# The second mixer's projections in another order, with half of the row transposes inside the scan

**Profiler page.** How to read it: one execution, slowest core, us unless ns; L and a number is a source line. 1 busy time by engine, 2 the same in 40 slices (tenths; PEclk the granted TensorE clock), 3 DMA queues, 4 the chain that set the end, 5 groups by cost and what they waited for, 6 DMA issues and landing times.

```text
span 2388.3 us, 42670 instructions
## 1 busy us (share of the span) xinstructions
PE 2251.9 (94%) x18686; PEld 2203.4 (92%) x18686; DVE 1547.5 (65%) x2036; ACT 1217.9 (51%) x1626; POOL 6.0 (0%) x12
## 2 busy tenths in 40 slices
PE   7998889888998999998998999999999999999997
PEld 7998889788998999998998999999999989999997
DVE  6655675466664665577767666566557776667655
ACT  5444544355444454555766444454445466645443
POOL 0000000000000000000000000000000000000000
PEclk9998899999999999999999999999999999999998
DMA  7653322243664556454444566546545543455652
GB/s 218 201 188 126 117 96 71 79 142 107 189 200 160 167 186 195 146 170 146 136 142 144 187 190 196 177 148 201 189 158 166 160 138 128 142 191 181 198 188 86
DMA packets 261674, 379.23 MB, mean 159 GB/s; under 512 B 11536, under 2 KB 146704, under 8 KB 261360
## 3 DMA queue, kind: packets, MB, share of 16 engines
q1 hardware_dynamic: 260880, 373.69, 49.1%
q0 software_dynamic: 608, 2.82, 0.4%
HBM read 375.42 MB, written 1.05 MB: 158 GB/s over the span
## 4 chain that ended last, share of the span: by engine, by line
PE 75%; DVE 15%; ACT 7%; issue 2%; DMA 1%; ACTq 0%; SPq 0%; DVEq 0%
PE acc L1017 67%; PE small L1017 8%; DVE w_lo L1431 5%; ACT w_hi L2099 2%; DVE m_x L1519 1%; ACT squares L2120 1%; DVE squares L1451 1%; ACT xn_hi L2112 1%; DVE m_conv_out L1519 1%; DMA w_raw<-w_in_dram 0%; DVE m_conv_in L1847 0%; ACT m_x L2157 0%; DVE h L1480 0%; DVE h L1488 0%; DVE tmp L1941 0%
## 5 line engine op out<-in xcount | busy, mean ns | idle before, releaser
L1431 DVE TENSOR_TENSOR w_lo<-w_raw,w_hi 128x1024 fp32r<-128x1024 f32 x708 | 853.0, 1223 | 525.6 <-ACT w_hi L2099 524.5
L1017 PE MATMUL acc<-xn_hi,w_hi 128*128 128x256 f32 x3648 | 1039.1, 285 | 52.4 <-DVE w_lo L1431 43.0
L1017 PE MATMUL acc<-xn_lo,w_hi 128*128 128x256 f32 x3648 | 1022.6, 280 | 0.0
L1017 PE MATMUL acc<-xn_hi,w_lo 128*128 128x256 f32 x3648 | 1022.2, 280 | 0.0
L2099 ACT CAST w_hi<-w_raw 128x1024 fp32r<-128x1024 f32 x708 | 724.9, 1047 | 474.0 <-PE acc L1017 455.9
L1017 PEld LDWEIGHTS acc<-xn_hi,w_hi 128*128 128x128 f32 x3648 | 699.4, 192 | 60.0 <-DVE w_lo L1431 47.8
L1017 PEld LDWEIGHTS acc<-xn_lo,w_hi 128*128 128x128 f32 x3648 | 699.1, 192 | 1.5 <-issue 1.4
L1017 PEld LDWEIGHTS acc<-xn_hi,w_lo 128*128 128x128 f32 x3648 | 697.9, 191 | 0.0
L1017 PE MATMUL acc<-g_hidden_lo,w_hi 128*128 128x256 f32 x704 | 197.1, 280 | 0.0
L1017 PE MATMUL acc<-g_hidden_hi,w_hi 128*128 128x256 f32 x704 | 196.4, 279 | 0.0
L1017 PE MATMUL acc<-g_hidden_hi,w_lo 128*128 128x256 f32 x704 | 196.4, 279 | 0.0
(11 more groups left out here) (364 smaller groups left out, 2995.6 us busy)
## 6 DMA issues: line engine op xcount, KB each, us to landing
w_raw<-w_in_dram SPq DMA_DIRECT2D x188, 512.0 KB, 3.8
w_raw<-ffn_wg_dram SPq DMA_DIRECT2D x88, 512.0 KB, 4.7
w_raw<-ffn_wu_dram SPq DMA_DIRECT2D x88, 512.0 KB, 3.8
w_raw<-ffn_wd_dram SPq DMA_DIRECT2D x88, 512.0 KB, 4.0
w_raw<-ffn_w_gate_dram SPq DMA_DIRECT2D x44, 512.0 KB, 4.9
w_raw<-ffn_w_up_dram SPq DMA_DIRECT2D x44, 512.0 KB, 4.2
w_raw<-ffn_w_down_dram SPq DMA_DIRECT2D x44, 512.0 KB, 4.0
w_raw<-m_w_out_dram SPq DMA_DIRECT2D x32, 512.0 KB, 4.5
```

The lines of the kernel that those rows point to most:

```text
L1017: return e.matmul(out, lhs, rhs, start=start, stop=True, skip_group_check=True)
L1431: e.tensor_tensor(lo, k.raw_view(i), hi.bitcast(F32), SUB).then_inc(dve.inc("w_lo", i), 1)
```

**Starting point.**

| what | value |
|---|---|
| median of 3 runs (range) | 2393.27 us (2390.98 to 2397.49) |
| profiled execution: its time / its span | 2390.12 us / 2388.3 us |
| TensorE (PE) busy | 2251.9 us, 94% |
| VectorE (DVE) busy | 1547.5 us, 65% |
| ScalarE (ACT) busy | 1217.9 us, 51% |
| one `w_lo` split on DVE / one `w_hi` on ACT, 128x1024 | 1223 / 1047 ns |
| chain that ended last | PE 75%, DVE 15%, ACT 7%, issue 2%, DMA 1% |

**Computes.**

```python
def hybrid_mixer_2(u, w_in, sc_conv_w, sc_w_out, m_conv_w, m_conv_b, m_dt_bias, m_A_log, m_D, m_norm, m_w_out, w_o):
    proj = u @ w_in                      # u is the rms-normed residual
    sc_b, sc_c, sc_x, m_z, m_xbc, m_dt, gate_a, gate_m = jnp.split(proj, PROJ_SPLITS, axis=-1)
    y_a = (sc_b * causal_depthwise_conv(sc_c * sc_x, sc_conv_w)) @ sc_w_out       # 3 taps
    xbc = jax.nn.silu(causal_depthwise_conv(m_xbc, m_conv_w) + m_conv_b)          # 4 taps, width 3072
    xs, bm, cm = jnp.split(xbc, (SSM_INNER, SSM_INNER + SSM_GROUPS * SSM_STATE), axis=-1)
    dt = jax.nn.softplus((m_dt + m_dt_bias).astype(jnp.float32))
    ...
    y = ssd_chunked(xh * dt[..., None], A * dt, bm, cm)                           # the scan: 4 groups, 2 chunks
    y = (y + m_D[:, None] * xh).reshape(b, s, SSM_INNER)
    y_m = grouped_rmsnorm(y * jax.nn.silu(m_z), m_norm, SSM_GROUPS) @ m_w_out
    merged = jax.nn.sigmoid(gate_a) * y_a + jax.nn.sigmoid(gate_m) * y_m
    return merged @ w_o
```

**Change tried.** The ten first blocks are put in another order and hold `gate_m`; `xbc` 2 and 3 move behind them and alternate with the `sc_b` blocks. The scan starts at the eighth step of this second part, which now has two `xbc` blocks, and of its eight row transposes (`ss_x`) the last four are issued inside its stages. The product c*x is scaled once by the squared row, which ScalarE forms once in a layer, in place of two scalings by the row.

```diff
--- before.py
+++ after.py
@@ -47,10 +47,11 @@
         out[f"merge{b}"] = (s // (2 * b) == t // (2 * b)) & (s % (2 * b) < b) & (t % (2 * b) >= b)
     return np.ascontiguousarray(np.stack([out[n].astype(np.float32) for n in CONSTS], axis=1))
 
-FIRST_BLOCKS = [("xbc", 4), ("c", 0), ("xbc", 5), ("c", 1), ("xbc", 0), ("x", 0), ("xbc", 1), ("x", 1),
-                ("xbc", 2), ("xbc", 3)]
-
-SCAN_AHEAD = (44, 46, 54, 58, 70, 74)
+FIRST_BLOCKS = [("xbc", 4), ("c", 0), ("xbc", 5), ("c", 1), ("xbc", 0), ("x", 0), ("gate_m", 0), ("xbc", 1),
+                ("x", 1), ("gate_m", 1)]
+SECOND_BLOCKS = [("xbc", 2), ("sc_b", 0), ("xbc", 3), ("sc_b", 1)]
+
+SCAN_AHEAD = (44, 46, 54, 58, 72, 76)
 
 PARAMS = [
     ("ffn1_pre_norm", 8), ("ffn1_post_norm", 8), ("mix_pre_norm", 8), ("mix_post_norm", 8),
@@ -704,7 +705,7 @@
         yield
         self.with_bank("ss_b", s)
         yield
-        for g in range(SSM_G):
+        for g in range(2):
             for i in range(2):
                 self.with_bank("ss_x", s, g, i)
                 yield
@@ -744,7 +745,10 @@
             if half == 1 and i == 1 and g + 1 < SSM_G:
                 self.step("ss_xe", s, g + 1)
             if half == 1:
-                yield from pause(2)
+                yield
+                if g in (1, 2):
+                    self.with_bank("ss_x", s, g + 1, i)
+                yield
             yield
         output(late)
         yield
@@ -764,6 +768,7 @@
             s.dt_tmp, s.to_end, s.e_a = sb("dt_tmp", [P, 2, SSM_H]), sb("to_end", [P, SSM_H]), sb("e_a", [P, SSM_H])
             s.b_rows, s.xdt = sb("b_rows", [P, 4, P]), sb("xdt", [P, 2, 2048])
             s.xe = sb("xe", [P, 512])
+            s.rows_sq = sb("rows_sq", [P, T])
             s.state = [sb(f"state{i}", [P, 512])[:, :] for i in range(2)]
             s.cb = [sb(f"cb{i}", [P, P])[:, :] for i in range(2)]
             s.m = Ring(f"decay{L}", [sb(f"decay{i}", [P, 512]) for i in range(2)])
@@ -795,6 +800,13 @@
                 else:
                     self.step("m2_" + kind, s, b, acc, i, xn.rms)
 
+            def ep_second(n, acc, i):
+                kind, b = SECOND_BLOCKS[n]
+                if kind == "xbc":
+                    ep_xbc(b, acc, i)
+                else:
+                    ep_sc_b(b, acc, i)
+
             first = self.linear(f"first{L}", xn, ep_first)
             for _ in range(KT + 1):
                 next(first)
@@ -823,8 +835,7 @@
 
             self.spread(apart(short_conv(), 2))
             weave(one_by_one(
-                self.linear(f"gate_m{L}", xn, lambda b, acc, i: self.step("m2_gate_m", s, b, acc, i, xn.rms)),
-                self.linear(f"sc_b{L}", xn, ep_sc_b),
+                self.linear(f"second{L}", xn, ep_second),
                 self.linear(f"gate_a{L}", xn, lambda b, acc, i: self.step("m2_gate_a", s, b, acc, i, xn.rms)),
                 self.linear(f"sc_out{L}", yain, lambda b, acc, i: self.step("m2_ya", s, b, acc, i))),
                 scan, start=8)
@@ -918,11 +929,9 @@
             w = A["w_in_2"][i]
             L[f"g1{i}_gate_up"] = gate_up_blocks(A["ffn1_wg_2"][i], A["ffn1_wu_2"][i])
             L[f"g1{i}_down"] = column_blocks(A["ffn1_wd_2"][i], 0, D)
-            at = {"xbc": 5120, "c": 1024, "x": 2048}
-            L[f"first{i}"] = [column_blocks(w, at[n] + 512 * b, at[n] + 512 * b + 512)[0]
-                              for n, b in FIRST_BLOCKS]
-            L[f"gate_m{i}"] = column_blocks(w, 9248, 10272)
-            L[f"sc_b{i}"] = column_blocks(w, 0, 1024)
+            at = {"xbc": 5120, "c": 1024, "x": 2048, "gate_m": 9248, "sc_b": 0}
+            for name, blocks in (("first", FIRST_BLOCKS), ("second", SECOND_BLOCKS)):
+                L[f"{name}{i}"] = [column_blocks(w, at[n] + 512 * b, at[n] + 512 * b + 512)[0] for n, b in blocks]
             L[f"gate_a{i}"] = column_blocks(w, 8224, 9248)
             L[f"sc_out{i}"] = column_blocks(A["sc_w_out_2"][i], 0, D)
             L[f"z{i}"] = column_blocks(w, 3072, 5120)
@@ -1851,17 +1860,16 @@
     def m2_c(s, b, acc, i, r):
         v.wait_ge(pe, "chunk", i)
         v.wait_ge(dve, "m2_pad", s.L)
-        v.wait_ge(act, "rms_rows_ready", r.n)
-        e.tensor_tensor(s.cx[:, 4 * b:4 * b + 4, 2:2 + T], four(acc.buf), k.rows(r, 4), MUL).then_inc(
+        v.wait_ge(act, "m2_rows_sq", s.L)
+        e.tensor_tensor(s.cx[:, 4 * b:4 * b + 4, 2:2 + T], four(acc.buf),
+                        s.rows_sq[:, :].unsqueeze(1).to_broadcast([P, 4, T]), MUL).then_inc(
             dve.inc("m2_c", s.L, b), 1)
         dve.mark("acc", acc.n)
 
     def m2_x(s, b, acc, i, r):
         view = s.cx[:, 4 * b:4 * b + 4, 2:2 + T]
+        v.wait_ge(pe, "chunk", i)
         v.wait_ge(dve, "m2_c", s.L, b)
-        e.tensor_tensor(view, view, k.rows(r, 4), MUL).then_inc(dve.inc(), 1)
-        v.wait_ge(pe, "chunk", i)
-        v.wait_ge(dve)
         e.tensor_tensor(view, view, four(acc.buf), MUL).then_inc(dve.inc("m2_x", s.L, b), 1)
         dve.mark("acc", acc.n)
 
@@ -2330,6 +2338,11 @@
         a.wait_ge(act)
         e.activation(x, x, ACT.Ln, bias=k.one[:, 0:1]).then_inc(act.inc("m2_softplus", s.L), 1)
 
+    def m2_c(s, b, acc, i, r):
+        if b == 0:
+            a.wait_ge(act, "rms_rows_ready", r.n)
+            e.activation(s.rows_sq[:, :], r.rows.buf, ACT.Square).then_inc(act.inc("m2_rows_sq", s.L), 1)
+
     def m2_short_tmp(s, n, tmp):
         a.wait_free(tmp, dve, act)
 
@@ -2418,7 +2431,7 @@
         begin, consts_wait, fence, fence_wait, split, narrow_split, pre_tiles, squares, rms_cols, rms_rows,
         release, post_gain, hidden, conv_first, conv_silu, fox_v, gdn_z, m1_gates, mem_load, mem_taken, mem_v,
         gp_beta, gp_cum, gp_square, gp_norm, gp_decay, gi_x, gi_y, gi_u, gs_norm, fox_scores, fox_turn,
-        fox_values, ma_scores, ma_turn, ma_values, m2_start, m2_dt, m2_short_tmp, m2_sc_b, m2_gate_m, m2_gate_a,
+        fox_values, ma_scores, ma_turn, ma_values, m2_start, m2_dt, m2_c, m2_short_tmp, m2_sc_b, m2_gate_m, m2_gate_a,
         reuse, m2_z, m2_yn, m2_merge, ss_cum, ss_b, ss_state, ss_decay, ple_split, ple_gate)}
     for name, args in k.plan:
         if name in steps:
```

**Estimate beforehand.** TensorE was taken to bound the kernel; about 5 us of 8.8 us given back, 1 us saved earlier and 2 us newly lost make 4 us a layer, 8 us for two: 2385 us, 8 in 10 between 2375 and 2396.

**Outcome.** Change in run time: +0.62%.

The changed kernel takes 2410.86 us in the median of six runs (2406.67 to 2425.68); the kernel before, run beside it, 2395.78 us (2390.98 to 2405.58). The ratio is 1.0062 with a 95% interval of 1.0032 to 1.0092: slower by about 15 us, where 8 us less was forecast.

A forecast was written before the change was run, and what follows sets the result against it.

The forecast's parts named there:

- the 2 us a layer that the prediction put down as newly lost in the scan: In the scan's first part, two xbc bursts of some 7 us and two Silus cost 2 us a layer.
- The rival that came true: TensorE stalls in the scan behind xbc bursts and Silus: some 14 us a layer, about 2403 us; slower had 0.19.
- The gain by order: Where xbc 2 and 3 follow each other, a light block behind each gives back about 5 of 8.8 us.
- the scalings: Two scalings of 1.218 us a layer are removed; 1 us a layer is saved in the earlier blocks.

**Why the prediction was wrong.**

**The main cause.** The change put two convolution blocks beside the scan, and with them two Silus into ScalarE's instructions in front of Exps that the scan needs at once. An Exp makes a decay matrix, which VectorE masks and TensorE multiplies with; it also lets go of a small PSUM bank. ScalarE takes its instructions in order: it stood 6.86 and 5.16 us in front of these Silus, until VectorE had done the last taps of the convolution. TensorE then waited 8.6 us for a masked decay, and 5.5 us with one of the row transposes that the change had moved into the scan, which needed a bank that an Exp held (the second layer has the same two waits, 8.6 and 5.5 us). With nothing but these two Silus moved four and two steps later, the kernel took 2388.6 us, 0.9951 of the kernel before (0.9924 to 0.9977), where the change as it was had 1.0062 (1.0032 to 1.0092). The two mixers fell from 657.34 to 631.67 us in the traces; before the change they were 644.59 us. TensorE and VectorE did the same instructions in the same order with the Silus at either place.

**The step that failed: the 2 us a layer that the prediction put down as newly lost in the scan.** TensorE waited 14.5 us for decays in the first layer, 1.4 us before: some 13 us newly lost, not 2. The prediction named the xbc bursts, the Silus and the queue, but the only measures beside the 2 us are busy times, VectorE's 25.42 and ScalarE's 29.31 of 40 us in the scan; no wait was worked out. The long wait was not an engine's full load. TensorE stood still from 1119.46 to 1128.04 us, and between 1117 and 1128 us VectorE worked 5.59 and ScalarE 7.26 of 11 us (length, PE, PEld, DVE, ACT, POOL, clock, DMA share, GB/s):

```profile
1117.00:1128.00 11.00, 2.46 (x16) 1.78 (x15) 5.59 (x10) 7.26 (x13) 0.00 (x0) 0.83 0.28 73
```

The two took turns: VectorE was busy up to the last taps at 1120.68 us while ScalarE stood at the Silu, and then had to wait for what had piled up behind it. ScalarE's busy share says nothing of an instruction in its queue that is not ready. And the row that told of it was in the trace of before: xbc 3's Silu already had its engine idle for 6.23 us.

```profile
1108.15 1.06 ACT L2163 ACTIVATE m_x<-m_x 128x1024 f32<-128x1024 f32 x1 [6.23 <-DVE m_x L1519]
1109.12 1.98 ACT L2099 CAST w_hi<-w_raw 128x1024 fp32r<-128x1024 f32 x2
```

There casts of weights stood behind it, whose splits are planned three chunks ahead of TensorE, and TensorE waited 0.94 us for the first of them. In the scan an Exp stands behind it, whose decay TensorE needs one stage later. The Trainium skill states, in "PSUM — Partial Sum Buffer", section "Engine vs sequencer instructions", that ScalarE's queue is strictly first in, first out; the traces agree: counted from the first taps of xbc 2, the Exp ended after 18.7 us behind the Silu, and after 9.5 us when it was planned ahead of it.

**The rival that came true.** The prediction named this side: Silus that break up the Exps, some 14 us a layer lost in the scan, 2403 us. The size of the loss was right (14.5 us of waits in the first layer); the time was 2410.86 us, and less than a fifth of the chance stood on all slower outcomes together. It set 9 us a layer given back against the loss, where the forecast's own sum had 6 (5 by order and 1 in the earlier blocks); with 6 it would have come to about 2409 us. What it did not have either is the clock. Behind the longer wait the granted clock was 0.50, the 1.2 GHz level:

```profile
1128.00:1131.00 3.00, 2.96 (x17) 2.63 (x18) 2.77 (x6) 2.34 (x7) 0.00 (x0) 0.50 0.39 106
```

Matmuls of 128x256 then started 0.21 us apart, against 0.11 to 0.12 us in front of the wait; 36 of them took 6.29 us, where the chain of before has 4.10 us for as many, and behind the second wait 24 took 3.87 us instead of 2.74. That is 3.3 us, taken together. Here are the first two, changed and before (start, length):

```profile
1129.89 6.29 PE acc L1026 x36
1186.85 4.10 PE acc L1017 x36
```

Not all of it is new: between 1120 and 1140 us the granted clock had a mean of 0.91 before the change and with the Silus moved, and of 0.74 in the changed kernel. With the Silus moved, the first layer's mixer was 13.7 us shorter: its waits for splits, masks, Exps and the Silu fell from 19.3 to 8.4 us, which is 10.9; the other 2.8 are of the size of what the clock took, which is argued and not shown, since the clock alone was not tried.

**The gain by order was forecast in the right size, and was covered up.** The prediction expected about 5 of the 8.8 us back that TensorE lost between 1080 and 1160 us of the first layer, where two convolution blocks followed each other. In the changed kernel the wait for `w_lo` in that layer's mixer fell from 9.8 to 4.4 us, and in the second layer's from 7.6 to 4.4. With the Silus moved, TensorE lacks 4.4 us of the 120 from 1060 to 1180 us (busy 39.49 of 40, then 18.07, 18.92, 19.10 and 20.00 of 20 us each); before, it lacked 9.9 us of the same 120 (18.94, 19.25, 13.67, 18.25, 20.00 and 20.00), so that 5.5 us came back. The new order was not run without the other two parts of the change; in the traces the four late row transposes alone took 2.1 us off the two mixers and the squared row alone added 0.9. If the parts add up, most of the 12.9 us that the kernel with the Silus moved gains there over the kernel before is the order's.

**One term was missing.** The scan, four steps earlier, ends in front of the z blocks (the 16 chunks of `m_z`): z takes 57.92 instead of 61.97 us. With the late transposes alone in the kernel before, the same 57.92 us appear, but 2.3 and 2.5 us of it return in the blocks ahead, in the first and the second layer, and the two mixers together gain 2.1 us.

**No gain shows from the scalings.** Two scalings of 1.218 us a layer were counted among what shortens the path, and 1 us a layer as saved in the earlier blocks. With c*x scaled once by the squared row, and nothing else changed, the kernel took 1.0004 of the time before (0.9981 to 1.0027). That interval reaches 4.6 us below the time before, so 1 us a layer is neither shown nor ruled out.

**Table loads** were suspected, since Silu and Exp alternate in the scan. A load took 1.28 us each time, and the change has eight more in the whole program (86 against 78). The Trainium skill, in "ScalarE: Activation LUTs", section "What ACT_TABLE_LOAD costs", has the same 1283 ns and sets a drain of about 1380 ns beside it; in this trace the Exp started 0.01 us after the load ended and the load 0.02 us after the Relus, so that no such drain shows. One load stands between Relus and Exp within each of the two long waits, 1.28 us of it, as one does in front of the first Exp before the change. The kernel with the Silus moved has 88 loads and is faster than both, so the loads do not explain the outcome.

**What to carry to other kernels.**

Before a producer is moved beside a tight chain, look at the idle time in front of each of its instructions on every engine, not at the engine's busy share: an instruction that waits 6 us for another engine holds up what is planned behind it on its own engine, ready or not. Plan such an instruction a few steps later, when its input is due, as far as its reader allows; here two such Silus, planned four and two steps later, were worth about 26 us in the two mixers, and turned a loss of 0.6% into a gain of 0.5%. Judge the two effects of a reordering apart, since a right gain and a new wait of greater size look like one small number.

**What was not expected of the hardware.**

One wait of 8.6 us cost more than its length: the granted clock was 0.50 right behind it, and 36 matmuls took 2.2 us more than the same number before the change. A switch of ScalarE's tables between Silu and Exp took 1.28 us and no more.
